# Feed-forward convolution of a two-block layer: outer taps read from PSUM instead of from a copy in SBUF

**Profile.** The page is one execution under the profiler, slowest core; times in us unless marked ns, Lnnn a source line. Parts: engine busy times, 40 slices in busy tenths (PEclk is TensorE's granted clock), DMA queues, the critical chain, the costliest instruction groups (busy, mean ns, idle before and its releaser), DMA issues.

```text
span 2424.9 us, 30770 instructions
## 1 busy us (share of the span) xinstructions
PE 2319.9 (96%) x11310; PEld 1921.6 (79%) x11310; DVE 1117.0 (46%) x1405; ACT 774.0 (32%) x1095; POOL 869.2 (36%) x851
## 2 busy tenths in 40 slices
PE   4998989999999999999999999999999999999998
PEld 3677778877888888888778888888788888888886
DVE  7897887689521444133463443353311212232224
ACT  3237885133310222034324445462121111212210
POOL 1356554434323333323222323232233333333331
PEclk9999999999999999999999999999999999999998
DMA  8220002544111111121131111102011111111132
GB/s 310 85 71 32 0 0 108 222 148 138 43 52 44 52 50 45 44 70 42 39 130 45 56 37 55 37 30 74 26 39 52 52 39 61 51 40 48 43 130 78
DMA packets 48222, 164.84 MB, mean 68 GB/s; under 512 B 4384, under 2 KB 6176, under 8 KB 48032
## 3 DMA queue, kind: packets, MB, share of 16 engines
q1 hardware_dynamic: 48160, 164.01, 20.2%
HBM read 155.61 MB, written 8.39 MB: 68 GB/s over the span
## 4 chain that ended last, share of the span: by engine, by line
PE 78%; DVE 8%; issue 3%; ACT 3%; DMA 1%; DVEq 0%; ACTq 0%; SPq 0%; POOL 0%
PE acc L741 58%; PE turn L997 6%; PE bank L1061 3%; PE bank L855 2%; DVE ADA L1691 1%; PE bank L1039 1%; PE acc L985 1%; PE acc L840 1%; PE turn L635 1%; PE acc L719 1%; DVE HL L1671 1%; PE acc L677 1%; DMA ADA<-in_ada 1%; PE bank L1135 1%; DVE CV L1976 1%
## 5 line engine op out<-in xcount | busy, mean ns | idle before, releaser
L741 PE MATMUL acc<-HH,WH 128*128 128x512 f32 x1584 | 490.6, 391 | 7.7 <-POOL WL L533 5.3
L741 PE MATMUL acc<-HH,WL 128*128 128x512 f32 x1584 | 488.5, 390 | 0.0
L741 PE MATMUL acc<-HL,WH 128*128 128x512 f32 x1584 | 488.5, 390 | 0.0
L530 POOL TENSOR_TENSOR WH<-WF,CON 128x16 fp32r<-128x16 f32 x186 | 55.7, 299 | 1178.5 <-PE acc L741 1034.8
L533 POOL TENSOR_TENSOR WL<-WF,WH 128x1024 fp32r<-128x1024 f32 (+3 forms) x186 | 442.2, 2378 | 15.5
L741 PEld LDWEIGHTS acc<-HH,WH 128*128 128x128 f32 x1584 | 296.8, 188 | 72.5 <-POOL WL L533 6.5
L741 PEld LDWEIGHTS acc<-HH,WL 128*128 128x128 f32 x1584 | 297.9, 188 | 62.1
L741 PEld LDWEIGHTS acc<-HL,WH 128*128 128x128 f32 x1584 | 297.7, 188 | 62.0
L531 POOL TENSOR_SCALAR WH<-WF 128x1008 fp32r<-128x1008 f32 (+3 forms) x186 | 194.3, 1045 | 0.0
L1976 DVE SCALAR_TENSOR_TENSOR CV<-EV,VEC,CV 128x1023 f32<-128x1023 f32 x44 | 94.0, 2137 | 199.2 <-ACT CV L1370 199.2
L1900 DVE SCALAR_TENSOR_TENSOR XT<-acc,MOD,XT 128x1024 f32 (+1 forms) x34 | 43.4, 1282 | 205.6 <-PE acc L741 205.5
(11 more groups left out here) (388 smaller groups left out, 4119.9 us busy)
## 6 DMA issues: line engine op xcount, KB each, us to landing
WF<-in_w SPq DMA_DIRECT2D x150, 512.0 KB, 3.6
ADA<-in_ada SPq DMA_DIRECT2D x15, 1024.0 KB, 13.6
ADA<-in_ada SPq DMA_DIRECT2D x6, 2048.0 KB, 11.0
BIAS<-in_bias SPq DMA_DIRECT2D x16, 576.0 KB, 3.7
XT<-in_xT SPq DMA_DIRECT2D x16, 512.0 KB, 10.5
ADA<-in_ada SPq DMA_DIRECT2D x3, 2560.0 KB, 9.3
WF<-in_w SPq DMA_DIRECT2D x24, 256.0 KB, 2.5
out_xT<-XT SPq DMA_DIRECT2D x1, 4096.0 KB, 12.6
```

Source lines behind the costliest of these rows:

```text
L530: pool.tensor_tensor(h[:, 0:FEW], f[:, 0:FEW], zero.to_broadcast([P, FEW]), ALU.add).then_inc(w_hi, 1)
L741: last = pe.matmul(acc[:, slot, HALF * c:HALF * c + HALF], w[slot][:, k, :], x[:, k, HALF * c:HALF * c + HALF], start=(k == 0 and w is WH ...
```

**Starting point.**

| | before |
|---|---|
| time, median of 3 | 2424.84 us |
| span of the profiled execution | 2424.9 us |
| TensorE (PE) matmul busy | 2319.9 us, 96% |
| VectorE (DVE) busy | 1117.0 us, 46% |
| ScalarE (ACT) busy | 774.0 us, 32% |
| GpSimd (POOL) busy | 869.2 us, 36% |
| share of the chain that ended last, TensorE | 78% |
| share of the chain that ended last, VectorE | 8% |

**Computes.**

```python
def conv_gated_ffn(h, w_up, conv_w, conv_b, w_down):
    u = h @ w_up
    up = jnp.pad(u, ((0, 0), (1, 1), (0, 0)))
    u = up[:, :-2] * conv_w[0] + up[:, 1:-1] * conv_w[1] + up[:, 2:] * conv_w[2] + conv_b
    gate, val = u[..., :D_FF], u[..., D_FF:]
    return (jax.nn.silu(gate) * val) @ w_down
...
        mod = c_act @ w_ada[l] + b_ada[l]
...
        h2 = rmsnorm(x, norm2_g[l]) * (1.0 + sc2) + sh2
        x = x + g2 * conv_gated_ffn(h2, w_up[l], conv_w[l], conv_b[l], w_down[l])
```

**Change tried.** ScalarE's copy of each up tile to `EV` is dropped. VectorE's two outer taps read the tile in `acc` (PSUM) itself. `acc_read`, which frees the slot for TensorE, is now counted by VectorE after its outer taps; ScalarE's centre tap counts a new semaphore `centre_done`, for which VectorE waits. `gated` now counts the multiplication alone. The order of each engine's instructions stays.

```diff
-        silu_done = sem("silu_done")
+        silu_done, centre_done = sem("silu_done"), sem("centre_done")
...
                     evac_wait(n)
                     if s == 0:
                         act.wait_ge(post_done, n)
-                    act.activation(EV[s][:, :], acc[:, s, :], ACT.Copy).then_inc(act_step, 1)
                     f = it + (f0 + FC * s)
                     act.activation(CV[s][:, :], acc[:, s, :], ACT.Identity, bias=vec("conv_b", f), scale=vec("conv_w", f + 44)
-                                   ).then_inc(acc_read, 1)
-                act.wait_ge(gated, it * 3 + (3 * f0 + 1))
+                                   ).then_inc(centre_done, 1)
+                act.wait_ge(acc_read, it * 2 + (N_UP[g] + 1))
                 act.activation(EV[0][:, :], CV[0][:, :], ACT.Silu).then_inc(silu_done, 1)
-                act.wait_ge(gated, it * 3 + (3 * f0 + 3))
+                act.wait_ge(gated, it + (f0 + 1))
                 act.activation(GH[:, block_of(it), :], CV[0][:, :], ACT.Copy).then_inc(gh_ready, 1)
...
             def shifted(s, f):
 
-                link(dve.scalar_tensor_tensor(out=CV[s][:, 1:T], in0=EV[s][:, 0:T - 1], scalar=vec("conv_w", f), in1=CV[s][:, 1:T],
+                link(dve.scalar_tensor_tensor(out=CV[s][:, 1:T], in0=acc[:, s, 0:T - 1], scalar=vec("conv_w", f), in1=CV[s][:, 1:T],
                                               op0=ALU.mult, op1=ALU.add))
-                return dve.scalar_tensor_tensor(out=CV[s][:, 0:T - 1], in0=EV[s][:, 1:T], scalar=vec("conv_w", f + 88),
+                return dve.scalar_tensor_tensor(out=CV[s][:, 0:T - 1], in0=acc[:, s, 1:T], scalar=vec("conv_w", f + 88),
                                                 in1=CV[s][:, 0:T - 1], op0=ALU.mult, op1=ALU.add)
 
             def gated_chunk(g, it):
                 f0 = sum(GROUPS[:g])
                 n = it * 2 + N_UP[g]
-                dve.wait_ge(acc_read, n + 1)
-                shifted(0, it + f0).then_inc(gated, 1)
+                dve.wait_ge(centre_done, it * 2 + (2 * f0 + 1))
+                shifted(0, it + f0).then_inc(acc_read, 1)
+                dve.wait_ge(centre_done, it * 2 + (2 * f0 + 2))
+                shifted(1, it + (f0 + FC)).then_inc(acc_read, 1)
+                dve.wait_ge(silu_done, it + (f0 + 1))
                 dve.wait_ge(acc_read, n + 2)
-                shifted(1, it + (f0 + FC)).then_inc(gated, 1)
-                dve.wait_ge(silu_done, it + (f0 + 1))
-                dve.wait_ge(gated, it * 3 + (3 * f0 + 2))
                 dve.tensor_tensor(CV[0][:, :], EV[0][:, :], CV[1][:, :], ALU.mult).then_inc(gated, 1)
```

**Effect.** New time over old: 1.0051, so slower.

The changed kernel takes 2437.45 us (median of 4 runs, 2433.55 to 2438.16) against 2425.07 us before (4 runs, the three of the table of before and one more, 2424.76 to 2425.77): ratio 1.0051, 95% interval [1.0037, 1.0066]. It is 12.4 us slower.

A forecast was written before the change was run, and what follows sets the result against it. TensorE was taken to bound the feed-forward part. From 2424.8 us, 12.4 us lost in the first group and 3 us gained at the group ends gave 2434.2; forecast 2434 us, between 2430 and 2439.

The forecast's parts named there:

- Steady pairs stall nowhere: Feed-forward pairs without modulation: centre tap and two PSUM taps take about 4 us of a 10.9 us tile; no gain there.
- 11 us are lost once: First group, third up tile: TensorE waits for VectorE's outer taps until 539.5 instead of starting at 528.47.
- Another 3 to 4 us: Third modulation: w_ada requested behind later weight loads, 9.3 us to land, so it starts late and stalls 3 to 4 us.
- About 2 us back: First group: the short waits for slots before the later modulated pairs vanish, returning about 2 us.
- some 12 us behind: First group's total: by the ninth tile TensorE is some 12 us later than in the kernel before.
- About 3 us gained at the group ends: Three group ends: copy's 0.9 us and a slow tap's excess of about 1.4 leave the chain; together about 3 us.
- The strongest way to the other side: First group: VectorE reaches the first taps before TensorE needs the slot; only group ends remain, 2421.5 us; no separate chance.

**Why the prediction was right, and which term it lacked.**

The main cause of the slowdown: a PSUM slot is now released by VectorE behind its outer taps, and in the first group VectorE has a late modulation of some 11 us ahead of them in its order. TensorE, the engine that bounds the kernel, waited 11.57 us for its third up tile and 3.68 us for its seventh, and ran at half clock for some microseconds after each. With VectorE's modulations moved behind the taps in the changed kernel, 15.2 us of waits became 2.4 and the time 2421.24 us, below the 2424.25 us of the kernel before; with the copy put back, the taps reading it again and only the late release kept it was 2444.62 us.

- "Steady pairs stall nowhere": right. Behind the first four pairs, which have a modulation ahead of them, TensorE waits for no slot of an up tile; a centre tap of 1.21 and two outer taps of 1.28 us fit well into the 10.9 us of the other slot's tile.
- "11 us are lost once" at the third up tile, from VectorE's arrival at the first outer tap: right, 11.57 us.
- Another 3 to 4 us in the third modulated pair because its tiles of `w_ada` are requested behind late weight loads: right, 3.68 us; with those requests moved ahead of the weight loads this wait vanished and the 11.6 us stayed (2434.93 us).
- About 2 us back from short waits of the kernel before: too small by 1.7. From the third tile's start to the ninth's end the kernel before took 607.83 - 528.47 = 79.4 us, where 7 x 10.89 = 76.2 would do; with the 0.5 us ahead of the third tile that is 3.7 us. The rows show 2.4 us of it as waits (1.9 for ScalarE, 0.5 for GpSimd); the other 1.3 is open.
- The step that failed is the sum for the first group, "some 12 us behind": it was 16.5 us in the trace. It lacked TensorE's slow restart. The third tile took 551.81 - 537.83 = 14.0 us and the seventh 600.92 - 588.05 = 12.9, against 10.9: 3.1 and 2.0 us more, with a granted clock that began at 0.50 and 0.51 of full. The sum with what was measured: 11.6 + 3.7 + 3.1 + 2.0 - 3.7 = 16.7.
- About 3 us gained at the group ends: right, 3.6 us from the ninth tile to the end. TensorE's waits for the low half of a group's last gated chunk (GL) fell from 3.7 to 0.9 us.
- Together 2434 us in the middle of the range were forecast and 2437.45 measured, inside the range. The two errors in the first group, 5 us too little for the restart and nearly 2 us too little for what comes back, are of opposite sign. With the restart alone put in, the sum would have come to 2434.2 + 5.1 = 2439.3 us, just above the range, so that the time fell inside it is in part luck.
- The strongest way to the other side, that VectorE reaches the first taps before TensorE needs the slot, is what moving the modulations behind brought about: 2421.5 us was the price given for it, 2421.24 us the time. That match is in part luck too: the price had only the group ends left, while 2.4 us of waits for the taps stayed, about as much as the short waits that went.

**What to carry to other kernels.**

When a change takes work off an engine but moves the release of a buffer to another engine, look at the instructions that stand ahead of the release in the new engine's order, at the one place where that order is fullest, not at its share of busy time: VectorE was busy 46% of the span, and its late release cost 15 us of waits in one group. Such a release wants nothing long ahead of it; here putting the modulations behind the taps turned a loss of 12 us into a gain of 3. And price a new wait of TensorE with the slow tile after it, from a row at the lower clock.

**What the runs showed of the hardware.**

What a wait cost TensorE on top of itself was neither in proportion to its length nor fixed by it. Behind waits of 11.57 and 3.68 us the next matmuls ran at a granted clock of 0.50 and 0.51, and the tile took 3.1 and 2.0 us more; in the kernel with `w_ada` asked for earlier the wait was again 11.57 us and the clock 0.50, but the tile took only 2.2 us more; in the kernel before with its modulations moved, a wait of 3.77 us was followed by two quick groups of matmuls and only then by slow ones (0.68 from 621.0 to 624.5); behind a wait of 2.12 us the clock stayed at 1.00.

VectorE's outer tap with both inputs in SBUF is held up by GpSimd, and with one input in PSUM it is not. In the kernel before, a tap that met GpSimd's split ended 1.09 us after it (1085.16 to 1086.25):

```profile
1082.77 2.39 POOL L533 TENSOR_TENSOR WL<-WF,WH 128x1024 fp32r<-128x1024 f32 x1
...
1083.63 2.62 DVE L1976 SCALAR_TENSOR_TENSOR CV<-EV,VEC,CV 128x1023 f32<-128x1023 f32 x1 [6.71 <-ACT CV L1370]
```

By tile, the same instruction before and after (count, then duration in ns, least/median/most):

```profile
L1976 DVE SCALAR_TENSOR_TENSOR CV<-EV,VEC,CV x44: 1273/2404/2745, 536.9 to 1170.7; 128x1023 f32<-128x1023 f32 x44
```

```profile
L1975 DVE SCALAR_TENSOR_TENSOR CV<-acc,VEC,CV x44: 1272/1282/1285, 535.2 to 1184.2; 128x1023 f32<-128x1023 f32 x44
```

In the kernel before, 30 of the 44 ran beside that split (L533) for over 0.1 us, and took 1.85 to 2.75 us; the other 14 took at most 1.28. In the changed kernel 39 of the 44 ran beside it, and all 44 take the same time. The holding up goes both ways: GpSimd's TENSOR_SCALAR that began at 562.51 in the kernel before, just behind the start of a tap at 562.38, took 2.04 us, where it took 1.04 at 1081.65. The Trainium skill ("SBUF — State Buffer", SBUF: two separate sides) says that the port pair which VectorE and GpSimd share is held as "an exclusive lock, not a bandwidth split", which a VectorE operation with two SBUF inputs contends for with a GpSimd operation that reads SBUF. The traces agree on both sides: 2.62 us where the tap had two SBUF inputs, at most 1.285 us where one came from PSUM. It freed 37.6 us of VectorE's time in this tap (94.0 to 56.4 us), of which the kernel got back no more than the 3.6 us behind the ninth tile, where the chain runs over the group ends.
